# Batches of unread matmuls in front of ten waits of TensorE in a hybrid encoder block

**Profile.** The page is one execution under the profiler, slowest core; times in us unless marked ns, Lnnn a source line. Parts: engine busy times, 40 slices in busy tenths (PEclk is TensorE's granted clock), DMA queues, the critical chain, the costliest instruction groups (busy, mean ns, idle before and its releaser), DMA issues. The chain is left out here.

```text
span 815.2 us, 10272 instructions; the slowest of 8 cores (803.3 to 815.2 us)
## 1 busy us (share of the span) xinstructions
PE 747.5 (92%) x3824; PEld 624.9 (77%) x3824; DVE 607.0 (74%) x778; ACT 422.3 (52%) x607; POOL 188.1 (23%) x270
## 2 busy tenths in 40 slices
PE   3898999899999999999999989799799987699996
PEld 3897878788888888888888755687577775578885
DVE  3642998878688795987778747587788776679996
ACT  5543345643443435343353445676476663578774
POOL 1000120705226161451713554110121120000000
PEclk9999999999999999999999999899999999889999
DMA  9604213120321312213121266828200007999994
GB/s 252 218 18 133 100 51 104 53 78 27 104 71 52 97 41 90 72 52 116 59 68 56 66 211 208 271 77 282 107 26 27 1 1 235 324 333 325 332 326 161
DMA packets 30161, 106.50 MB, mean 131 GB/s; under 512 B 4000, under 2 KB 4384, under 8 KB 29984
## 3 DMA queue, kind: packets, MB, share of 16 engines
q1 hardware_dynamic: 29088, 102.70, 39.3%
q0 software_dynamic: 1024, 3.15, 1.3%
HBM read 103.22 MB, written 2.62 MB: 130 GB/s over the span
## 5 line engine op out<-in xcount | busy, mean ns | idle before, releaser
L189 DVE TENSOR_TENSOR w_lo<-w_raw,w_hi 128x1024 fp32r<-128x1024 f32 x117 | 147.9, 1290 | 65.2 <-ACT w_hi L185 64.6
L199 PE MATMUL proj<-hT_hi,w_hi 128*128 128x512 f32 x384 | 156.2, 407 | 3.2 <-DVE w_lo L189 2.0
L200 PE MATMUL proj<-hT_lo,w_hi 128*128 128x512 f32 x384 | 152.9, 398 | 0.0
L201 PE MATMUL proj<-hT_hi,w_lo 128*128 128x512 f32 x384 | 151.9, 396 | 0.0
L185 ACT ACTIVATE w_hi<-w_raw 128x1024 fp32r<-128x1024 f32 x117 | 120.1, 1055 | 59.1 <-PE proj L201 35.9
L737 DVE SCALAR_TENSOR_TENSOR conv_sum<-conv_in,vec,conv_sum 128x1024 f32<-128x1024 f32 x96 | 129.4, 1348 | 3.4
L199 PEld LDWEIGHTS proj<-hT_hi,w_hi 128*128 128x128 f32 x384 | 73.1, 190 | 19.7 <-DVE w_lo L189 2.2
L201 PEld LDWEIGHTS proj<-hT_hi,w_lo 128*128 128x128 f32 x384 | 73.0, 190 | 16.9
L200 PEld LDWEIGHTS proj<-hT_lo,w_hi 128*128 128x128 f32 x384 | 73.2, 191 | 15.6
L529 POOL TENSOR_TENSOR conv_in<-conv_in,vec 128x14 f32<-128x14 f32 x48 | 12.4, 259 | 246.7 <-ACT conv_in L634 246.7
L685 ACT ACTIVATE conv_sum<-conv_sum 128x1024 f32<-128x1024 f32 x24 | 25.5, 1061 | 77.0 <-DVE conv_sum L737 77.0
(11 more groups left out here) (340 smaller groups left out, 1776.3 us busy)
## 6 DMA issues: line engine op xcount, KB each, us to landing
w_raw<-in_stream SPq DMA_DIRECT2D x126, 512.0 KB, 5.1
w_raw_more<-in_stream SPq DMA_DIRECT2D x47, 512.0 KB, 12.7
n_x<-in_x SPq DMA_DIRECT2D x8, 512.0 KB, 9.1
group_rows<-in_rows POOLq DMA_DIRECT2D x8, 256.0 KB, 4.4
scratch_y<-y_off POOLq DMA_DIRECT2D x8, 128.0 KB, 3.0
probs<-scratch_y SPq DMA_DIRECT2D x1, 1024.0 KB, 9.0
n_row<-in_rows SPq DMA_DIRECT2D x1, 512.0 KB, 7.5
conv_sum<-in_rows SPq DMA_DIRECT2D x1, 512.0 KB, 6.6
```

The lines of the kernel that those rows point to most:

```text
L189: self.nc.vector.tensor_tensor(self.lo_of(n)[:], self.raw_of(n)[:], self.hi_of(n)[:].bitcast(F32), ALU.subtract).then_inc(self.lo_done, 1)
L199: pe.matmul(out, a[0], b[0], start=start, stop=False)
L200: pe.matmul(out, a[0], b[1], start=False, stop=False)
L201: return pe.matmul(out, a[1], b[0], start=False, stop=stop)
```

**Old kernel.**

| what | value |
|---|---|
| time, median of 2 | 819.32 us (818.53 to 820.1) |
| the profiled execution: time, span of its slowest core (core 6) | 817.11 us, 815.2 us |
| spans of cores 0 to 7 | 813.5, 813.3, 808.6, 813.2, 803.3, 814.6, 815.2, 804.2 us |
| mean granted clock of cores 0 to 7 | 0.973, 0.977, 0.981, 0.975, 0.980, 0.974, 0.971, 0.977 |
| PE, DVE, ACT, POOL busy, core 6 | 92%, 74%, 52%, 23% |
| PE idle before: the first turned block; the two blocks of the second norm; the attention stage's first instruction | 13.2, 8.1, 5.4 us |

**Computes.**

```python
h = rms_norm(x, norm_mix_pre)
z, xbc, dt_raw, q_lat, kv_lat, k_rope, gate_lin = split_cols(h @ w_in, IN_SPLITS)
xs, Bm, Cm = split_cols(silu(centred_depthwise_conv(xbc, conv_w, conv_b)), ...)
y = ssd_chunked(xh, dt_f, a_f, Bm, Cm) + flip(ssd_chunked(flip(xh), ...)) + d_skip * xh
y_ssm = grouped_rms_norm(y * silu(z)) @ w_ssm_out
attn = block_attention(q_full, k_full, v)          # 16 heads, 64 + 32 rotary columns, low-rank q and kv
y_mla = attn @ w_mla_out
mixed = (g_ssm * y_ssm + g_mla * y_mla) @ w_out
x = x + rms_norm(mixed, norm_mix_post)
hm = rms_norm(x, norm_mlp_pre)
x = x + rms_norm(square(relu(hm @ w_up)) @ w_down, norm_mlp_post)
```

**Patch.** A helper issues matmuls whose result nobody reads, and ten places call it: one in the norm stage, four in the scan (the one at the end of the stage included), three in the attention, two in the tail. Each writes a PSUM bank that is free at that point, from operands that are already there; five places get an explicit wait for that bank's earlier readers, and in `scores` three waits move ahead of two others. No other instruction changes. The batches have 11, 9, 12, 20, 20, 4, 6, 4, 5 and 18 matmuls; 48 of the 109 are 512 columns wide and 61 are 256 wide.

```diff
--- before.py
+++ after.py
@@ -201,6 +201,12 @@
     return pe.matmul(out, a[1], b[0], start=False, stop=stop)
 
 
+def keep_busy(pe, spare, rows, moving, times):
+
+    for _ in range(times):
+        pe.matmul(spare, rows, moving, start=True, stop=True)
+
+
 def stage_norm(nc, ap, keep, sem):
 
     with ExitStack() as ctx:
@@ -217,6 +223,7 @@
         turned = [ps(f"n1_turned{s}", [P, D_MODEL]) for s in range(2)]
         kv_ps = [ps(f"kv_ps{s}", [P, KV_W]) for s in range(2)]
         q_ps = ps("qlat_ps", [P, QR])
+        spare = ps("n1_spare", [P, HALF])
         x_loaded = [sem(f"n1_x_loaded{s}") for s in range(4)]
         row_loaded, consts = sem("n1_row_loaded"), keep["consts"]
         sums_done, means_done, roots_done, rstd_done = sem("n1_sums"), sem("n1_means"), sem("n1_roots"), sem("n1_rstds")
@@ -349,6 +356,8 @@
                     pe.wait_ge(kv_copied, p - 1)
                 for j in range(4):
                     if p == 0:
+                        if j == 1:
+                            keep_busy(pe, spare[:], hT[0][:, 0, cols(0)], hT[0][:, 0:KT // 2, cols(0)], 11)
                         pe.wait_ge(w.lo_done, T_KV + j + 1)
                     tile = [t[(T_KV + j) % HL][:, 0:2 * KV_W].rearrange("p (k c) -> p k c", k=2) for t in (w.hi, w.lo)]
                     for k in range(2):
@@ -376,6 +385,7 @@
                 last.then_inc(w.used, 1)
 
 
+END_BUSY, HM_BUSY = 20, 18
 GATE_QUARTERS = 2 * D_MODEL // HALF
 DRAIN = 2 * GATE_QUARTERS
 
@@ -426,7 +436,8 @@
         proj = [ps(f"proj{s}", [P, HALF]) for s in range(3)]
         turned = ps("turned", [P, SEQ])
         ps_state = ps("ps_state", [P, HALF])
-        left, right = ps("ps_own", [P, HALF])[:, 0:GW], ps("ps_chunk", [P, HALF])[:, 0:GW]
+        chunk = ps("ps_chunk", [P, HALF])
+        left, right, spare = ps("ps_own", [P, HALF])[:, 0:GW], chunk[:, 0:GW], chunk[:, GW:HALF]
         rot = y_off[:].rearrange("p d c -> p (d c)").rearrange("p (n t r) -> p n t r", n=4, t=TT)
 
         flat = [t[:].rearrange("p d c -> p (d c)") for t in xs]
@@ -1032,6 +1043,9 @@
 
             def segments(g):
 
+                if g == 1:
+                    pe.wait_ge(pad_in, 10)
+                    busy(proj[12 % 3][:, 0:GW], 12)
                 pe.wait_ge(step_made, g + 1)
                 pe.wait_ge(tok_done, 3 * g + 1)
                 for d in range(2):
@@ -1067,15 +1081,23 @@
                 if g is not None and not in_psum(g):
                     states_mm(g, 7, TT)
 
+            def busy(spare, times):
+                keep_busy(pe, spare, hT[0][:, 0, EDGE:EDGE + P], hT[0][:, 0, EDGE:EDGE + GW], times)
+
             pe.wait_ge(keep["consts"], 8)
             for s in range(SLOTS):
                 tiles = list(slot_tiles(s))
                 if unit(s):
                     project(s, tiles[0])
                 if 0 <= s - UNITS < DRAIN:
+                    if s == UNITS + 3:
+                        pe.wait_ge(pad_in, 2 * UNITS)
+                        busy(proj[2][:, 0:GW], 20)
                     q, j = divmod(s - UNITS, 2)
                     project_gates(q, 2 * j)
                 if s == 4:
+                    pe.wait_ge(pad_in, 2 * s)
+                    busy(proj[(2 * s + 2) % 3][:, 0:GW], 9)
                     weights_mm()
                 if unit(s - 2):
                     turn(s - 2)
@@ -1118,6 +1140,8 @@
                 g = at(s, 2)
                 if g is not None:
                     segments(g)
+            pe.wait_ge(y_diag, GROUPS)
+            busy(spare, END_BUSY)
 
 
 PAIRS = A_HEADS // 2
@@ -1471,6 +1495,9 @@
 
         @block.tensor
         def _(pe):
+            def busy(spare, times):
+                keep_busy(pe, spare, latT[0][:, 0, 0:P], latT[0][:, 0, 0:HALF], times)
+
             def keys(j, half):
 
                 n = T_K + j // 4
@@ -1497,14 +1524,16 @@
 
             def scores(h):
                 j, s = divmod(h, 2)
+                if h < 2:
+                    pe.wait_ge(rope_copied, 2)
+                    pe.wait_ge(y_lo, 4)
+                    pe.wait_ge(v_lo, 2 * TT)
+                if h == 0:
+                    busy(ps_s[0][:, 0:HALF], 4)
                 pe.wait_ge(k_lo, k_count(j, 1, s))
                 pe.wait_ge(qt_lo, j + 1)
                 if h >= 2:
                     pe.wait_ge(exp_done, h - 1)
-                else:
-                    pe.wait_ge(rope_copied, 2)
-                    pe.wait_ge(y_lo, 4)
-                    pe.wait_ge(v_lo, 2 * TT)
                 for half in range(2):
                     hs = slice(half * HALF, (half + 1) * HALF)
                     last = three(pe, ps_s[h % 2][:, hs], [t[0:QK, s * P:(s + 1) * P] for t in qT[j % 2]],
@@ -1606,6 +1635,9 @@
                 scores(2 * j + 1)
                 if j:
                     probs_v(j - 1, 0, PV_FIRST)
+                if j == 0:
+                    pe.wait_ge(gated, 1)
+                    busy(ps_pt[:, 0:HALF], 6)
                 if more:
                     keys(j + 1, 1)
                 if j:
@@ -1613,6 +1645,7 @@
                 turn_p(2 * j)
             turn_p(A_HEADS - 1)
             probs_v(PAIRS - 1, 0, TT)
+            busy(ps_s[1][:, 0:HALF], 4)
 
 
 def stage_tail(nc, ap, keep, sem):
@@ -1823,8 +1856,10 @@
                         turn(FF0 + c, ff[c % 2], ff_done, (c + 1, c + 1))
 
             product(acc[1], attT, 0, T_MLA, True, True)
+            keep_busy(pe, acc[0][:, 0:HALF], attT[0][:, 0, :], attT[0][:, 0:HK, :], 5)
             turn(MIX, mixed, mixed_done, (1, 2))
             product(acc[2], mixT, 0, T_OUT, True, True, MIX)
+            keep_busy(pe, acc[0][:, 0:HALF], attT[0][:, 0, :], attT[0][:, 0:HK, :], HM_BUSY)
             turn(HM, mixed, hm_done, (1, 2))
             for step in FF_ORDER:
                 kind, b = step
```

**Outcome.** The kernel now needs 0.69% less time.

The kernel takes 814.71 us (median of 11) against 819.78 us before (median of 10, measured alongside). The ratio is 0.9931 with a 95% interval of 0.9911 to 0.9951, so 0.7% or 5.7 us less.

The account below looks back on a forecast made before the run. TensorE was taken to bound most of the kernel, slowed by the low clock behind its waits. Terms of 6.5 - 0.5 = 6 us, a little more on cores with more gaps, gave 812.5 us, 804 to 819.5 in 8 of 10 cases.

Parts of the forecast that it names:

- the sum of 6 us: All places together: low clock won back, 6.5 us, less about 0.5 us of cost, gives 6 us.
- The last 0.8 us of the forecast: Beyond the summed 6 us, the prediction said only "a little more on cores with more gaps".
- Start of the attention and its second key block: Attention: about 0.8 us gained at each of the two places, since part comes back as waits on splits.
- 2 us for the batch of 18 ahead of the second norm: Tail: 3 us of idling left, 2 of the 4 to 5 us lost at low clock come back.
- the tail's first batch brings nothing: Tail, first batch: no gain, as the chain there runs through 20.9 us of weight loads.
- the loads only cap the gain: Tail, second batch: the load engines are at share 1.00 and cap its gain, counted as 2 us.
- 1.6 + 0.8 + 0.5 - 0.5 = 2.4 us: Gains of 1.6 us in the norm stage, 0.8 at 160 us, 0.5 at 485 us; cost 0.5, batch of 9.
- 1.6 us in the norm stage: Norm stage: 1.6 us lost at the low clock after 2.77 us of idling comes back.
- The cost of 0.5 us for the batch of 9: Batch of 9, in a place with little idling: costs about 0.5 us.
- 18 us for all: All 109 matmuls: 18 us of TensorE time, nearly all put where it idles anyway.

**Why the prediction was right, and where its terms were off.**

**Outcome.** The prediction was 812.5 us with 804 to 819.5, that is 6.8 us less than the 819.3 us then known. Measured: 814.71 us, ratio 0.9931 (0.9911 to 0.9951), 5.7 us less. Direction, range and mechanism held: TensorE ran less at its low clock, and the kernel got faster by that. Of the terms several did not hold, and that the sum of 6 us came within 0.3 us of the measured 5.7 is luck: the attention brought more than counted, and the norm stage and the tail next to nothing that the times or traces show. The last 0.8 us of the forecast had no term of its own.

**The main cause** is the time that TensorE spends at the low clock (1.2 for 2.4 GHz) behind its waits: 35.5 us per core before and 14.5 us after. With the same 109 matmuls made 4 columns wide, at the same places and behind the same waits, the low clock was back at 34.5 us per core and the ratio to the kernel before was 0.9993 (0.9976 to 1.001): nothing of the gain was left.

**Only part of the 21 us came back.** Matmuls take twice as long at the low clock, so 21 us less of it are at most 10.5 us, and 5.7 us were measured. The Trainium skill ("TensorE: Matmul & The Clock Gate", section "HAM oscillation — how this bites in real kernels") prices the low clock in this way, as its time times 1 - 1.2/2.4; worked out by that page's figure, an estimate for the change is 10.5 us. The measured 5.7 us (4.0 to 7.3 by the interval) are about half of that. Part of the low time lay over waits: TensorE was busy in 29.3 of its 35.5 us per core before and in 12.2 of 14.5 us after, so 17.1 us of busy time were sped up, which is worth 8.5 us at most. Where the rest can be followed, it came back as longer waits behind the faster work, in the tail above all.

**Start of the attention and its second key block: right, but too small.** I counted 0.8 us each and expected the rest to come back as waits. The four batches at the scan's end and in the attention, alone, measured 0.9956 (0.9939 to 0.9972): 3.6 us on the slowest core, 2.7 us averaged over the cores. (One of the four, at the attention's end, had no term in my sum.) At the start of the attention 18 transposes run directly behind the barrier; they went from 4.1 to 2.2 us on core 6, and the first key matmul came 2.8 us after the stage's first in place of 4.7 (medians of the cores). At the second key block, TensorE of core 6 before:

```profile
580.63 0.39 PE L201 MATMUL ps_s<-kT_hi,qT_lo 96*128 96x512 f32 x1
584.01 0.80 PE L199 MATMUL ps_k<-latT_hi,w_hi 128*128 128x512 f32 x1 [2.99 <-DVE kT_lo L1364]
584.60 0.63 PE L200 MATMUL ps_k<-latT_lo,w_hi 128*128 128x512 f32 x1
585.03 0.63 PE L201 MATMUL ps_k<-latT_hi,w_lo 128*128 128x512 f32 x1
...
586.74 1.29 PE L1522 MATMUL ps_pt<-ident,probs 128*128 128x128 f32 x8
```

and after (L207 is the helper's matmul):

```profile
578.44 1.56 PE L207 MATMUL ps_pt<-latT_hi 128*128 128x512 f32 x6
581.59 0.50 PE L199 MATMUL ps_k<-latT_hi,w_hi 128*128 128x512 f32 x1 [1.59 <-DVE kT_lo L1388]
581.92 0.39 PE L200 MATMUL ps_k<-latT_lo,w_hi 128*128 128x512 f32 x1
582.15 0.40 PE L201 MATMUL ps_k<-latT_hi,w_lo 128*128 128x512 f32 x1
...
583.08 1.03 PE L1551 MATMUL ps_pt<-ident,probs 128*128 128x128 f32 x8
584.64 0.50 PE L199 MATMUL ps_s<-kT_hi,qT_hi 96*128 96x512 f32 x1 [0.53 <-DVE kT_lo L1388]
```

The wait for VectorE's split was there either way (3.0 us empty before, 1.56 us of batch and 1.59 us empty after), and the batch cost nothing. Behind it the matmuls started every 0.23 us in place of every 0.43, and the eight transposes took 1.03 us in place of 1.29. A part did come back, as the 0.53 us wait on the next split. All 8 cores had a low clock within a few us of this place before, none after.

**The tail: the term that failed.** I counted 2 us for the batch of 18 ahead of the second norm. Leaving out both batches of the tail moved the ratio only from 0.9931 to 0.9947, which the intervals can't tell from nothing (they leave room for up to 0.4%). Averaged over cores and runs it was 806.4 us with them and 805.6 us without, measured apart. And from the tail's first to its last matmul the cores took 131.8 us before, 132.3 us with the whole change and 131.6 us with the tail's batches left out (means of one execution each), although the low clock ahead of the MLP fell from 10.9 to 5.1 us with them. The traces show two reasons.

The first is where the batch ends. It fills the front of the wait, and the norm goes on for long behind it. TensorE, core 6 before:

```profile
712.73 1.12 PE L1805 MATMUL tail_turned<-ident,mixed 128*128 128x128 f32 x4 [7.13 <-DVE mixed L1775]
...
715.61 0.78 PE L199 MATMUL tail_acc<-w_hi,hmT_hi 128*128 128x512 f32 x1
716.19 0.63 PE L200 MATMUL tail_acc<-w_lo,hmT_hi 128*128 128x512 f32 x1
```

and after:

```profile
701.95 4.25 PE L207 MATMUL tail_acc<-attT_hi 128*128 128x512 f32 x18
709.53 0.66 PE L1838 MATMUL tail_turned<-ident,mixed 128*128 128x128 f32 x4 [3.33 <-DVE mixed L1808]
711.65 1.12 PE L1838 MATMUL tail_turned<-ident,mixed 128*128 128x128 f32 x4 [1.45 <-DVE mixed L1808]
712.41 0.78 PE L199 MATMUL tail_acc<-w_hi,hmT_hi 128*128 128x512 f32 x1
712.99 0.63 PE L200 MATMUL tail_acc<-w_lo,hmT_hi 128*128 128x512 f32 x1
```

The MLP's first matmuls, which are back to back and on the path, run at the low clock in both. Over the cores, 2.4 to 7.6 us of idling followed the batch, and the low clock behind the MLP's first matmul lasted 3.6 us per core before and 3.4 us after, on all 8 cores. So the loss at the MLP's start stayed as it was; what went is low clock ahead of it.

The second is ScalarE's order of work, which I missed: ahead of the norm's square it splits the third weight tile of the MLP, which the norm doesn't need, and waits for that tile's load. The chain that ended last shows it in the kernel before (core 6, where the output projection ended at 705.6 us):

```profile
685.72 20.90 DMA w_raw<-in_stream
706.64 1.06 ACT w_hi L185
707.71 1.28 ACT L1705
709.21 1.01 ACT tail_junk L1696 x2
```

Here w_hi is that split and tail_junk the square. ScalarE, core 7 after, where TensorE had ended the output projection at 695.5 us:

```profile
696.09 1.06 ACT L185 ACTIVATE w_hi<-w_raw 128x1024 fp32r<-128x1024 f32 x1 [5.52 <-DMA w_raw<-in_stream]
697.37 1.06 ACT L185 ACTIVATE w_hi<-w_raw 128x1024 fp32r<-128x1024 f32 x1 [0.22 <-DMA w_raw<-in_stream]
699.06 1.06 ACT L185 ACTIVATE w_hi<-w_raw 128x1024 fp32r<-128x1024 f32 x1 [0.62 <-DMA w_raw<-in_stream]
...
701.55 1.01 ACT L1729 ACTIVATE tail_junk<-tail_acc 128x1024 f32<-128x1024 f32 x1
```

The chain that ended last, same core, goes through that load as well:

```profile
676.98 22.06 DMA w_raw<-in_stream
699.06 1.06 ACT w_hi L185
```

Over the cores the split of that tile ended 31.0 us after the tail's first matmul before and 31.3 us after: it didn't move. The output projection ended 1.3 us earlier (27.6 for 28.9), and the square began 5.1 us behind it in place of 3.5. I had used this load of 20.9 us as the reason why the tail's first batch brings nothing; it ends behind the output projection, so it holds the second norm too, where I let the loads only cap the gain. From the square to the MLP's first matmul it took 6.5 us in both, so the low clock over that stretch, which is mostly waiting, shows no price. The tail's loads move 325 GB/s at a DMA share of 1.00 from 724 to 790 us:

```profile
724.00:790.00 66.00, 66.00 (x309) 55.02 (x308) 60.10 (x55) 51.79 (x56) 0.00 (x0) 1.00 1.00 325
```

The Trainium skill ("HBM Reference", section "Specifications (TRN2)") gives about 358 GB/s per core when both cores of a pair stream; the 325 GB/s agree in kind, as all 8 cores stream here.

That loads hold a part of the tail is shown by halving those of the MLP: with all ten batches the stretch from the tail's first to its last matmul went from 132.3 to 129.1 us, without the tail's two from 131.6 to 130.2 us (six kernels with whole loads lie from 130.6 to 132.3 us). How much of the batches' gain each of the two reasons takes is not settled. With half loads the tail's two batches were worth 1.1 us in the traces and 1.4 us in the times averaged over cores and runs (802.6 for 804.0 us), and nothing that the slowest core's times could tell (810.47 and 810.72 us, intervals of half a per cent). To put the norm ahead of that split, or the batch at the end of the wait, would test the two directly; neither was tried.

**Norm stage and scan: the sum was right, its parts were not.** I counted 1.6 + 0.8 + 0.5 - 0.5 = 2.4 us; those four batches alone measured 0.9973 (0.9961 to 0.9984), 2.2 us. The largest of these terms, 1.6 us in the norm stage, failed, because the batch of 11 isn't in the wait that it was meant for. It stands ahead of the second weight tile, and the wait of 2.77 us stands ahead of the fourth, on every core 18 matmuls into the product. Core 6 after:

```profile
16.39 3.17 PE L207 MATMUL n_spare<-hT_hi 128*128 128x512 f32 x11
...
24.90 0.66 PE L199 MATMUL kv_ps<-w_hi,hT_hi 128*128 128x352 f32 x1 [3.43 <-DVE w_lo L189]
```

On this core the wait was no shorter, and behind it the clock was low for 6.8 us in place of 3.4. On the seven others the batch used up the wait from ahead (1.6 to 5.2 us of it before, at most 1.3 us after), and the clock fell there on none of them, against three before. From the stage's first matmul on the weights to the first input projection it took 46.2 us before, 46.0 us with the whole change and 45.9 us with those four batches alone (means of the cores). From there to the attention it went from 449.0 to 447.1 us with the four alone, so most of the 2.2 us seems to come from the scan. That is one execution each, and 447.9 us were taken there with only the batches at the scan's end and in the attention, so the split isn't shown. Between 135 and 165 us, 7 of 8 cores had 3.4 us of low clock before and none had any after. The cost of 0.5 us for the batch of 9 came from one core: core 6 waited 0.4 us there, the seven others 1.6 to 2.0 us, and the batch took 1.2 us. At 485 us the batch of 20, which took 3.0 us and left another 1.1 to 2.8 us of idling behind it, kept the clock on 3 cores of 8 only.

**The price of the batches: a little low.** I had 18 us for all; on core 6 they took 20.9 us (PE busy on the helper's line). At the full clock the wide ones started every 0.23 us, as estimated, and those of 256 columns every 0.12 to 0.14 us; the eleven of the norm stage, partly at the low clock, took 0.28 us each. Little of it can be on the path on that core, as TensorE sat idle directly behind nine of the ten; the one without is that of the norm stage.

**What to carry to other kernels.**

Where an engine with a gated clock waits and then has a block of work that nobody else paces, a batch of unread matmuls as wide as the kernel's own, inside the wait, can be worth more than the wait looks; here it cost little as long as idle time was left behind it. Look how much is left, though: with 0.6 to 2.6 us of idling behind the batch, at the start of the attention, 7 of 8 cores kept the clock, with 1.1 to 2.8 us, at 485 us, 3 of 8, and with 2.4 to 7.6 us ahead of the MLP none. Check in the trace after the change that the batch is in the wait that it was sized for. Price it place by place: here the gain was found where the work behind the wait is back to back and on the path, and not where the next step waits for a load, even through another engine's order of work. Read idle time on several cores, not only on the slowest, as it differed from 0.4 to 2.0 us at one and the same wait.

**What was not expected of the hardware.**

- Twenty matmuls of 4 columns took 2.29 us and twenty of 256 columns 2.56 us at the same place on core 6, with 0.9 us of idling behind either. After the narrow ones the clock was low on 8 of 8 cores, after the wide ones on 1 of 8. PE's busy share in the profile doesn't tell the two apart.
- A mean granted clock of 0.976 before and 0.989 after (medians of the cores) differ by 0.013, while the time differs by 0.007.
